# Three dense projections behind the page loop: full float32 products against three single-pass products of high and low parts

## The diff under test

The right halves of output tiles 0 to 3, output tiles 4 to 7, the query projection and the output projection of cross attention are now three float32r products each, with both parts of weights and activations. VectorE makes the high part of a weight tile in a pair of buffers (`w_high`, `wo_high`) and the low part in place in the ring (`late_split`); the last two `w_xo` tiles and the first two MLP tiles are split by ScalarE (high) and VectorE (low) while the projection runs. ScalarE makes the high parts of the activations (`mix_high`, `h_high`, `xo_high`), VectorE the low parts (`mix_low`, `x_low`, `xo_low`). The left halves of tiles 0 to 3, in the page tail, stay in float32. The cached values of sequences 0 to 3 and one MLP tile are loaded behind the last query tile, because their place in SBUF is used until then.

```diff
--- before.py
+++ after.py
...
@@ -667,14 +683,23 @@
                 sp.dma_start(kmcT[:, b % 4, :, :, :].rearrange("p m h c -> p (m h c)"), mk_t[b]).then_inc(
                     S(f"kmc_in{b % 4}"), 16)
 
+            def load_cached_values(b):
+
+                sp.dma_start(vmc[b], mv[b]).then_inc(S("vmc_in"), 16)
+
             for b in range(4):
                 load_cached_keys(b)
-            for b in range(NB):
-                sp.dma_start(vmc[:, b, :, :], mv[b]).then_inc(S("vmc_in"), 16)
+            for b in range(4, NB):
+                load_cached_values(b)
             for n in range(W_XQ, W_F1):
                 load_tile(n)
-            for n in range(W_F1, W_F1 + SLOTS - 4):
+            for n in range(W_F1, W_F1 + SLOTS - 5):
                 load_tile(n)
+            b, n = PLAN[("xq", XH - 1, 1)]
+            sp.wait_ge(bank_full[b], n)
+            for b in range(4):
+                load_cached_values(b)
+            load_tile(W_F1 + SLOTS - 5)
             for b in range(4, NB):
                 if b % 2 == 0:
                     sp.wait_ge(S("kmcT_used"), b // 2 - 1)
@@ -1192,11 +1217,27 @@
             meet(pe, 4)
 
 
+            def split_product(name, j, src, halves, ready):
+
+                tile = late_splits[name] + j
+                pe.wait_ge(S("late_split"), tile - W_OUT + 1)
+                outs = {c: reopen(pe, (name, j, c)) for c in halves}
+                for k in range(KD):
+                    ready(k)
+                    for n, (ew, ex) in enumerate(TERMS):
+                        w = ring_low[:, tile % SLOTS, :] if ew else w_high[:, tile % 2, :]
+                        for c in halves:
+                            ins = mm(outs[c][:, 0:HALF], w[:, k * P:(k + 1) * P],
+                                     src[ex][:, k, c * HALF:(c + 1) * HALF],
+                                     start=(k == 0 and n == 0), stop=(k == KD - 1 and n == 2))
+                            if k == KD - 1 and n == 2:
+                                filled(ins, (name, j, c))
+
+            mixed = (mix_high, mix_low)
             for j in range(4):
-                half_output(j, 1)
+                split_product("wo", j, mixed, (1,), lambda k: pe.wait_ge(S("mix_low"), 1 if k < 4 else 3))
             for j in range(4, KD):
-                s = slot(pe, W_OUT + j)
-                project(("wo", j), lambda k: ring[:, s, k, :], mixT, KD)
+                split_product("wo", j, mixed, (0, 1), lambda k: pe.wait_ge(S("mix_low"), 5))
             def query_squares(u):
 
                 pe.wait_ge(S("acc"), KD - 1 + 2 * u + 2)
@@ -1227,8 +1268,8 @@
                 filled(ins, ("cs", t, u))
 
             for j in range(XH):
-                s = slot(pe, W_XQ + j)
-                project(("xq", j), lambda k: ring[:, s, k, :], hTk, KD, name=None if j else "x")
+                split_product("xq", j, (h_high, x_low), (0, 1),
+                              lambda k: pe.wait_ge(S("normed"), normed["x"] + k + 1))
                 if j == 2:
                     query_squares(0)
                     prompt_scores(0)
...
@@ -1305,19 +1355,24 @@
             turned_sample(3)
             prompt_values(2)
             sample_values(1)
+            turned_values(0)
             prompt_values(3)
-            for g in range(2):
-                b, n = PLAN[("cv", g)]
-                pe.wait_ge(bank_free[b], n)
-                o = reopen(pe, ("cvT", g))
-                for h in range(XH):
-                    ins = tr(o[:, h * P:(h + 1) * P], cv[:, g, h * P:(h + 1) * P], ident)
-                filled(ins, ("cvT", g))
-            pe.wait_ge(S("xoT_p"), XH)
-            pe.wait_ge(S("xoT_s"), 2 * XH)
+            turned_values(1)
             for j in range(KD):
-                s = slot(pe, W_XO + j // 2)
-                project(("xo", j), lambda k: ring[:, s, (j % 2) * 4 + k, :], xoT, XH)
+                tile = W_XO + j // 2
+                pe.wait_ge(S("late_split"), tile - W_OUT + 1)
+                for c in range(2):
+                    o = reopen(pe, ("xo", j, c))
+                    for k in range(XH):
+                        if j == 0:
+                            pe.wait_ge(S("xo_low"), XH + 1 if c else k + 1)
+                        kk = (j % 2) * XH + k
+                        for n, (ew, ex) in enumerate(TERMS):
+                            w = ring_low[:, tile % SLOTS, :] if ew else wo_high[:, tile % 2, :]
+                            ins = mm(o[:, 0:HALF], w[:, kk * P:(kk + 1) * P],
+                                     (xo_low if ex else xo_high)[:, k, c * HALF:(c + 1) * HALF],
+                                     start=(k == 0 and n == 0), stop=(k == XH - 1 and n == 2))
+                    filled(ins, ("xo", j, c))
 
 
 
@@ -1686,14 +1741,19 @@
                 sequence(i * 2 + 1, 1)
                 sequence(i * 2 + 2, 0)
             sequence(NB - 1, 1, last=True)
+            act.wait_ge(S("pv_out"), NB - 1)
+            for k0, c0, c1 in ((0, HALF, NT), (4, HALF, TP), (0, 0, HALF), (4, 0, HALF)):
+                nc.scalar.copy(mix_high[:, k0:k0 + 4, c0:c1], mixT[:, k0:k0 + 4, c0:c1]).then_inc(S("mix_high"), 1)
             exponentials(NB - 1)
             o = full(act, "oms")
-            freed(nc.scalar.copy(mixT[:, 4:8, TP:NT], o[:, 0:256].rearrange("p (j c) -> p j c", j=4)), "oms")
+            nc.scalar.copy(mix_high[:, 4:8, TP:NT], o[:, 0:256].rearrange("p (j c) -> p j c", j=4)).then_inc(
+                S("mix_high"), 1)
             meet(act, 4)
 
 
             for k in range(KD):
                 act.wait_ge(S("x_mix"), 5 + k if k < 4 else 2 * k + 2)
+                A(h_high[:, k, :], xT[:, k, :], ACT.Copy, scale=gn[:, G_X + k:G_X + k + 1]).then_inc(S("x_high"), 1)
                 if k > 4:
                     act.wait_ge(S("acc"), k - 4)
                 A(sq_x[:, k % 4, :] if k else acc, xT[:, k, :], ACT.Square,
@@ -1738,9 +1798,7 @@
             def prompt_values(h):
 
                 o = full(act, ("co", h))
-                nc.scalar.copy(xoT[:, h, 0:TP], o[:, :]).then_inc(S("xoT_p"), 1)
-                act.wait_ge(S("xoT_p"), h + 1)
-                act.nop().then_inc(bank_free[PLAN[("co", h)][0]], 1)
+                nc.scalar.copy(xo_high[:, h, 0:TP], o[:, :]).then_inc(S("xo_high"), 1)
 
             for n in range(len(pairs) + 4):
                 if n < len(pairs):
@@ -1773,8 +1831,20 @@
             freed(nc.scalar.copy(cv[:, 0, :], o[:, :]), ("cv", 0))
             for h in range(1, XH):
                 prompt_values(h)
+            act.wait_ge(S("xoT_s"), 2 * XH)
+            nc.scalar.copy(xo_high[:, :, TP:NT], xo_s).then_inc(S("xo_high"), 1)
+
+            def ring_high(dst, tile, name):
+
+                act.wait_ge(slot_in[tile % SLOTS], 16 * (tile // SLOTS + 1))
+                nc.scalar.copy(dst, ring[:, tile % SLOTS, :, :].rearrange("p k c -> p (k c)")).then_inc(S(name), 1)
+
             for k in range(KD):
                 act.wait_ge(S("x_cross"), 2 * k + 2)
+                if k in (1, 3):
+                    ring_high(wo_high[:, k // 2, :], W_XO + 2 + k // 2, "late_high")
+                if k in (4, 5):
+                    ring_high(wr[:, k - 4, 0, :], W_F1 + k - 4, "w_high")
                 A(hr[:, 0, k, :], xT[:, k, :], ACT.Copy, scale=gn[:, G_FF + k:G_FF + k + 1]).then_inc(S("h_high"), 1)
                 if k > 4:
                     act.wait_ge(S("acc"), ACC_FF - KD + 1 + k - 4)
@@ -2294,29 +2364,66 @@
                 sequence(i * 2 + 1, 1)
                 sequence(i * 2 + 2, 0)
             sequence(NB - 1, 1, last=True)
+            def mix_lows(n, k0, c0, c1):
+
+                dve.wait_ge(S("mix_high"), n)
+                V.tensor_tensor(mix_low[:, k0:k0 + 4, c0:c1], mixT[:, k0:k0 + 4, c0:c1],
+                                mix_high[:, k0:k0 + 4, c0:c1], ALU.subtract).then_inc(S("mix_low"), 1)
+
+            def add_half(name, sem, n, j, c):
+
+                o = full(dve, (name, j, c))
+                r = xT[:, j, c * HALF:(c + 1) * HALF]
+                V.tensor_tensor(r, r, o[:, 0:HALF], ALU.add).then_inc(S(sem), 1)
+                dve.wait_ge(S(sem), n + 1)
+                dve.nop().then_inc(bank_free[PLAN[(name, j, c)][0]], 1)
+
+            def add_to_x(name, sem, order, then):
+                for n, (j, c) in enumerate(order):
+                    add_half(name, sem, n, j, c)
+                    if c == 1:
+                        then(j)
+
+            def late_split(n):
+
+                tile = W_OUT + n
+                dve.wait_ge(slot_in[tile % SLOTS], 16 * (tile // SLOTS + 1))
+                if n < 4:
+                    full(dve, ("wo", n, 0))
+                if n >= 2:
+                    full(dve, last_read[tile - 2])
+                src = ring[:, tile % SLOTS, :, :].rearrange("p k c -> p (k c)")
+                V.tensor_copy(w_high[:, tile % 2, :], src).then_inc(S("late_high"), 1)
+                dve.wait_ge(S("late_high"), n + 1)
```

(154 more changed lines are left out.)

## The computation

```python
# 1. mixer: GLA heads (512 wide) beside MLA heads (512 wide); samples attend 16 pages of 128 tokens each
x = x + jnp.concatenate([og, om], axis=-1) @ w_out           # 1024 x 1024

# 2. cross attention into 256 memory tokens, 4 heads of width 128
h = rms_norm(x, g_x)
q = rms_norm((h @ w_xq).reshape(B, T, 4, 128), g_xq)         # 1024 x 512
s = jnp.einsum('bthd,bnhd->bhtn', q, mk) * 128 ** -0.5
p = softmax(s)
o = jnp.einsum('bhtn,bnhd->bthd', p, mv).reshape(B, T, 512)
x = x + o @ w_xo                                             # 512 x 1024

# 3. MLP, hidden 4096
u = jnp.maximum(rms_norm(x, g_ff) @ w_ff1, 0)
x = x + (u * u) @ w_ff2
```

## Where the time went without the edit

| | |
|---|---|
| time, median of 3 | 1188.43 us |
| profiled execution, span | 1188.4 us |
| PE busy | 1153.6 us (97%) |
| DVE busy | 606.1 us (51%) |
| ACT busy | 367.3 us (31%) |
| POOL busy | 309.0 us (26%) |
| chain that ended last | PE 88%, POOL 5%, DVE 3%, ACT 2% |

### Profiler output for the unedited kernel

The page is one execution under the profiler, slowest core; times in us unless marked ns, Lnnn a source line. Parts: engine busy times, 40 slices in busy tenths (PEclk is TensorE's granted clock), DMA queues, the critical chain, the costliest instruction groups (busy, mean ns, idle before and its releaser), DMA issues.

```text
span 1188.4 us, 21985 instructions
## 1 busy us (share of the span) xinstructions
PE 1153.6 (97%) x8064; PEld 1022.7 (86%) x8064; DVE 606.1 (51%) x1062; ACT 367.3 (31%) x855; POOL 309.0 (26%) x180
## 2 busy tenths in 40 slices
PE   7999999999999999999999989999999999999997
PEld 4799896677889999999777855899999999999996
DVE  0649553777576666777421164444354444443442
ACT  4321114455554544555210153333310003330000
POOL 0126123540476767776502100300000000000000
PEclk9999998999999999999999999999999999999999
DMA  8423102040454344444044220222222222322102
GB/s 337 168 89 89 58 1 63 29 159 11 143 151 129 110 140 122 117 138 143 1 163 174 71 90 14 93 90 72 87 77 84 88 73 87 89 71 89 53 0 80
DMA packets 61601, 114.18 MB, mean 96 GB/s; under 512 B 6577, under 2 KB 41554, under 8 KB 61458
## 3 DMA queue, kind: packets, MB, share of 16 engines
q1 hardware_dynamic: 60946, 111.33, 30.0%
q0 software_dynamic: 576, 1.84, 0.4%
HBM read 107.90 MB, written 5.25 MB: 95 GB/s over the span
## 4 chain that ended last, share of the span: by engine, by line
PE 88%; POOL 5%; DVE 3%; ACT 2%; issue 1%; DMA 1%; POOLq 0%; SPq 0%; DVEq 0%; ACTq 0%
PE bank L1333 34%; PE bank L724 8%; PE bank L786 6%; PE bank L1136 4%; PE bank L1138 4%; PE bank L804 4%; PE bank L1137 4%; POOL stat L2633 4%; PE bank L748 2%; PE bank L1092 2%; PE bank L1163 2%; PE bank L966 2%; PE bank L1046 2%; PE bank L952 1%; PE bank L1066 1%
## 5 line engine op out<-in xcount | busy, mean ns | idle before, releaser
L1333 PE MATMUL bank<-hr,wr 128*128 128x288 f32 x1536 | 205.2, 296 | 1.0 <-DVEq L2313 1.0
L1333 PEld LDWEIGHTS bank<-hr,wr 128*128 128x128 f32 x1536 | 204.9, 189 | 1.4 <-issue 1.4
L1333 PE MATMUL bank<-ur,wr 128*128 128x288 f32 x1536 | 205.3, 296 | 0.0
L1333 PEld LDWEIGHTS bank<-ur,wr 128*128 128x128 f32 x1536 | 205.0, 189 | 0.1
L2633 POOL TENSOR_TENSOR stat<-stat,cst 128x32 f32<-128x32 f32 x32 | 175.2, 5476 | 2.5
L1136 PE MATMUL bank<-wq_high,c_parts 128*128 128x288 f32 x512 | 156.7, 306 | 1.0 <-ACT mixT L1638 1.0
L1138 PE MATMUL bank<-wq_low,c_parts 128*128 128x288 f32 x512 | 151.5, 296 | 0.0
L2423 DVE CAST wr<-ring 128x1024 fp32r<-128x1024 f32 x64 | 44.4, 694 | 208.9 <-PE bank L1333 208.2
L1137 PE MATMUL bank<-wq_high,c_parts 128*128 128x288 f32 x512 | 150.5, 294 | 0.0
L2192 DVE TENSOR_REDUCE stat<-hT 128x8 f32<-128x512 f32 x128 | 86.8, 683 | 62.1 <-ACT hT L1656 60.3
L1136 PEld LDWEIGHTS bank<-wq_high,c_parts 128*128 128x128 f32 x512 | 96.1, 188 | 7.7 <-issue 7.1
(11 more groups left out here) (395 smaller groups left out, 1815.3 us busy)
## 6 DMA issues: line engine op xcount, KB each, us to landing
ring<-in_ring_w_dram SPq DMA_DIRECT2D x106, 512.0 KB, 3.6
arena<-in_page_rows_dram SPq DMA_DIRECT2D x128, 144.0 KB, 2.2
hT<-in_ckv_t_dram SPq DMA_DIRECT2D x64, 128.0 KB, 2.1
arena<-in_ckv_t_dram SPq DMA_DIRECT2D x64, 128.0 KB, 2.1
arena<-in_mk_t_dram SPq DMA_DIRECT2D x8, 512.0 KB, 3.3
arena<-in_cache_mv_dram SPq DMA_DIRECT2D x8, 512.0 KB, 10.4
mixT<-in_x_dram SPq DMA_DIRECT2D x1, 2048.0 KB, 13.0
out_dram<-hT SPq DMA_DIRECT2D x4, 512.0 KB, 3.2
```

What stands on the lines that cost most here:

```text
L1333: ins = mm(outs[c][:, 0:HALF], w[:, ew, k, :], src[:, ex, k0 + k, c * HALF:(c + 1) * HALF], start=(start and k == 0 and n == 0), stop=(sto ...
```

## Timing with the edit

Change in run time: -1.6%.

The kernel after the change takes 1168.45 us, the median of four runs (1165.83 to 1172.15), against 1187.81 us before in the same series (1186.71 to 1189.75): a ratio of 0.9841, 95% interval 0.9825 to 0.9857. It is 19.4 us faster. The forecast, 1172.5 us with a range from 1169.5 to 1178, had the direction and the mechanism, and its range missed the time by 1 us on the fast side.

The account below looks back on a forecast made before the run. The prediction took the kernel around the change to be bound by TensorE, issuing without gaps; 1188.4 - 19 (products) + 3 (waits and low parts) = 1172.4 us, predicted as 1172.5 us, range 1169.5 to 1178.

Parts of the forecast that it names:

- The step on the products: In the changed projections, 448 records of 0.244 us become 672 of 0.134: 19 us less, all on the path.
- The step on waits: In the half tiles and cross attention's output tiles, VectorE's splitting was expected to bring 1 to 2.5 us of waits.
- A term put at a cost: Before the last projection, the low parts of the values lie behind the samples' outputs, worth about 0.5 us.
- the forecast's worry: In the four half tiles, VectorE gets 3.2 us for 3.5 us of work or more, so waits were expected.
- The strongest other side that the forecast named: Two buffers for high parts hide no splits; TensorE waits for all sixteen, 31 us: 1200 us; chance of slower 0.03.

## Afterwards

### Why the direction was right and the range too high

**What made the kernel faster.** In four places (the right halves of output tiles 0 to 3, output tiles 4 to 7, the queries, the output projection of cross attention) 224 products of 128x288 went from plain float32, about 0.49 us each with TensorE working without a gap, to three single-pass products of 0.134 us, 0.40 us together. TensorE's time is the path there, so the stretch from the first right half to the end of the queries shrank from 80.93 to 68.10 us and the last projection from 32.29 to 28.02 us: 17.1 of the 21.3 us between the profiled executions, whose medians lie 19.4 us apart. Shown by experiment: with one plain float32 product of the high parts in place of the three, and all splitting, copying, loading and reordering kept, the stretches were 80.91 and 32.48 us and the kernel took 1187.58 us against 1187.14 before (ratio 1.0002, 0.9985 to 1.0018). Within 2 us, the gain is in the products. The Trainium skill, "FP8 and Floating Point Precision", section "TensorE Precision Notes", has true float32 as four passes of the array; that agrees with 0.49 us for one product against 0.134 us for a single pass (3.7 times).

**The step on the products** (448 records of 0.244 us become 672 of 0.134 us, 19 us less) was right within 1 us: the 160 products of the first stretch took 77.4 us, their 480 successors about 64.2 us, which makes some 18.5 us for all 224.

**The step on waits failed: it was sized at twice what came.** The forecast added 3 us: 1 to 2.5 us because a half tile (24 products, one half of an output tile) gives VectorE 3.2 us for 3.5 us of work and a tile of the last projection 3.2 us for 3.4, and 0.5 us ahead of the last projection. TensorE's own new waits were 0.2 us in the half tiles, 0.3 us in the first output tile of the last projection and 0.3 us ahead of the MLP. Counted as what the two stretches lack to the 18.5 us of the products, the waits and the restarts behind them cost about 1.5 us. The work was also taken as too much: VectorE needed 2.3 us in the first half tile and 3.2 us in the second, and only four of the eight tiles of the last projection bring it a weight's low part. Comparing work with time per tile was besides the wrong measure for a stretch of four tiles: VectorE started it with two tiles already split (a split is the cast and the subtraction of one weight tile) in the tail of the page loop, and has to use up that lead before TensorE waits. In VectorE's timeline the third tile's split ended at 613.8 us and TensorE, 48 products of 0.134 us after 608.21 us, wanted it at 614.6 us; only the fifth tile's came late, at 621.4 us for 621.1 us.

**A term put at a cost was a gain.** Ahead of the last projection the forecast had 0.5 us of cost and nothing for the order of the transposes. With one half of the samples' transposes moved forward, TensorE went into the last projection without the wait of 0.8 us that stood there before, and made nine products while the last low parts were still being made. With plain products but that order kept, at the clock of before, the scores and values took 40.31 us instead of 41.46.

**The wait for the fifth tile came, by the traces, from a collision and not from the amount of work.** VectorE after the change, 611 to 626 us, and GpSimd beside it (start us, us, instruction):

```profile
612.55 1.23 DVE L2398 TENSOR_TENSOR ring_low<-ring,w_high 128x1024 fp32r<-128x1024 f32 x1
...
615.75 1.22 DVE L2398 TENSOR_TENSOR ring_low<-ring,w_high 128x1024 fp32r<-128x1024 f32 x1
...
618.95 2.42 DVE L2398 TENSOR_TENSOR ring_low<-ring,w_high 128x1024 fp32r<-128x1024 f32 x1
...
623.36 2.36 DVE L2398 TENSOR_TENSOR ring_low<-ring,w_high 128x1024 fp32r<-128x1024 f32 x1
```

```profile
618.87 1.43 POOL L2820 TENSOR_TENSOR rstd<-rstd,arena 128x576 f32<-128x576 f32 x1 [31.95 <-ACT arena L1759]
623.21 1.43 POOL L2820 TENSOR_TENSOR rstd<-rstd,arena 128x576 f32<-128x576 f32 x1 [2.91 <-ACT arena L1759]
```

The same subtraction takes 1.23 us alone and 2.42 or 2.36 us when it starts within 0.15 us of GpSimd's addition of 1.43 us. At 1.23 us the fifth tile's split would have ended at 620.2 us, before it was wanted. With one of the three products left out, the cast was the one that met the addition and took 1.88 us instead of 0.69. What a later start costs is less (a cast and the addition it met, after the change, then with one product left out):

```profile
627.54 1.43 POOL L2820 TENSOR_TENSOR rstd<-rstd,arena 128x576 f32<-128x576 f32 x1 [2.91 <-ACT arena L1759]
628.69 0.83 DVE L2396 CAST w_high<-ring 128x1024 fp32r<-128x1024 f32 x1 [0.23 <-DVE xT L2377]
...
627.28 1.43 POOL L2820 TENSOR_TENSOR rstd<-rstd,arena 128x576 f32<-128x576 f32 x1 [2.91 <-ACT arena L1759]
627.80 1.46 DVE L2396 CAST w_high<-ring 128x1024 fp32r<-128x1024 f32 x1 [0.23 <-DVE xT L2377]
```

With 0.28, 0.91, 1.28 and 1.35 us of the addition left when VectorE's instruction starts, it grows by 0.14, 0.77, 1.13 and 1.19 us: all but 0.15 us of what is left. VectorE's addition to `xT`, which reads PSUM, stayed at 0.46 us beside the same addition (at 628.01 us). This was read from traces; no run moved GpSimd's addition away. The Trainium skill, "SBUF — State Buffer", section "SBUF: two separate sides", says that VectorE and GpSimd share a pair of ports as an exclusive lock held for a whole instruction. The four cases agree with that: VectorE's instruction stands still until the addition ends, where a shared rate would have let it go on.

**How far the waits are from mattering.** They are hidden, not absent. With 1.4 us more of VectorE in each of twelve splits, TensorE waited 3.4 us at the half tiles and 1.2 us in the first query tile, and not at all for a split made behind a full tile (6.4 us of products), and the kernel took 1178.63 us, 10.2 us more. So the forecast's worry was about the right place; the actual load stopped just short of it. With one product of three left out, 30 us less for TensorE brought only 8.4 us, since VectorE's 5.06 us a full tile then no longer fit into 4.3 us: TensorE waited 13.6 us more, and its granted clock was lower. The strongest other side that the forecast named, double buffers that hide nothing (1200 us), did not occur: a full tile's 6.4 us held even 1.4 us more without a wait.

**What is left of the 4 us between 1172.5 and 1168.45 us.** About 1.5 us are the waits (3 forecast, some 1.5 measured) and 1.2 us the order of the transposes; the products gave 0.5 us less than forecast. The median of before in the same series was 0.6 us lower than the one the forecast started from. The remaining 1.2 us are within what the clock does from run to run: the four runs of after took 1172.2 us at a mean granted clock of 0.988 and 1165.8 us at 0.995, with the other two between, and a last 13 runs of before 1191.2 us (0.988) to 1184.3 us (0.993). A lower bound only 3 us below the estimate left no room for half the waits not coming and a good clock at once. The direction was no luck, since the products bring it; which side of the bound the median fell on was within the spread of the runs.

### What to carry to other kernels

Where TensorE is the path and works on plain float32, three single-pass products of high and low parts saved about 0.08 us per 128x288 product here, provided another engine makes the parts behind it; price that engine's work against its lead over the whole run of tiles, not tile by tile, and count its collisions with GpSimd at their lengthened durations (2.4 us instead of 1.2 for the subtraction of a 128x1024 tile). Do not price a wait of TensorE by its own length: behind one wait of 2.4 us TensorE's products started 0.24 us apart instead of 0.134 for 3 us, and with 4.8 us of added waits the kernel was 10 us slower.

### What was not expected of the hardware

The clock. After the change it stayed at 1.00 from 608 us to the end of the queries and for 20 us into the scores, at first with TensorE busy but for 0.2 us and then over a wait of 0.9 us at 678.6 us. In the kernel with more casts a wait of 2.4 us (PE busy for 0.40 of 2 us) was followed by the level of 1.2 GHz, and it fell again behind 676 us, after a wait of 0.4 us and 1.95 us of products only 8 columns wide. After the change the same narrow products, 1.68 us of them at 666.5 us and without a wait, were not followed by a fall; which of the two brings it on is open. The Trainium skill, "TensorE: Matmul & The Clock Gate", section "Part 1: The HAM clock gate", says that the throttled state is the default and activity lifts it; in the kernel with more casts the lower level came behind a wait, which then cost its length and the slow spell behind it. But in the profiled execution of before it was also at 0.77 and 0.50 from 80 to 84 us, where the trace has no wait of TensorE, and at 1.00 in the same place after the change. So a wait is not shown to be the cause each time. The spread of a kernel's runs, 6 to 7 us here, goes with the same granted clock: 6.3 us between 0.988 and 0.995 after the change, and 5 us between the means of two runs each at 0.988 and 0.993 before it.
